# Expert rows by indirect DMA, pooling means in fp32r parts, four weight pieces ahead of a pass

## The diff under test

- The normed tokens are stored in DRAM (`hn_dram`) and, from the second pass on, the rows of a pass are fetched by an indirect DMA into `g_rows`; eight transposes turn them. The first pass still gathers by `perm`.
- The sum over the experts lies in DRAM (`sum_dram`). An indirect DMA with addition scatters the gated rows of the pass before; empty slots go to spare rows. The last pass is added by four fp32 products with `pickT`.
- The row numbers come from four small products of `pick` with the token numbers and gates (`slots_of`) and a few GpSimd steps.
- The means are fp32r products of two token parts with fp32r bands, the third token block padded with zeros; the projections behind them are plain fp32 products straight from the raw weights.
- Filler matmuls stand in four places; `M_LEAD` goes from 2 to 4.

```diff
-    M_LEAD = 2
+    M_LEAD = 4
+        hn_dram = nc.dram_tensor("hn_dram", (SEQ, D), F32).ap()
+        sum_dram = nc.dram_tensor("sum_dram", (SEQ + P, D), F32).ap()
...
@@ sync
+            sp.wait_ge(scattered, 16 * n_pass)
+            sp.dma_start(racc[:, :, :], sum_dram[0:SEQ, :].rearrange("(a p) d -> p a d", p=P)).then_inc(sum_in, 16)
...
@@ gpsimd
+            with pool.Fori(0, n_pass) as t:
+                after(y_done, 2 * t + 2)
+                pool.indirect_dma_start(sum_dram[:, :], bass.IndirectOffsetOnAxis(ap=put[0:CAP, 0:1], axis=0), y_rows[0:CAP, :],
+                                        None, compute_op=ALU.add).then_inc(scattered, 16)
+                after(scattered, 16 * t + 16)
+                after(slots_copied, t + 1)
...
+                pool.tensor_copy(slot_gate, next_slots[:, 2:3]).then_inc(slots_held, 1)
...
+                after(slots_copied, t + 2)
+                pool.tensor_copy(take[:, :], next_slots[:, 0:1]).then_inc(pool_step, 1)
+                after(pool_step, 5 * t + 6)
+                after(gath_ready, TT * t + TT)
+                pool.indirect_dma_start(g_rows[0:CAP, :], None, hn_dram[:, :],
+                                        bass.IndirectOffsetOnAxis(ap=take[0:CAP, 0:1], axis=0)).then_inc(rows_in, 16)
...
@@ scalar
-            def y_high(t):
-
+            def y_out(t):
                 act.wait_ge(sub_done, Q_MOE + PASS_S * (t + 1))
-                act.wait_ge(slot_gate_done, 1 + t + 1)
+                act.wait_ge(slots_held, t + 1)
+                act.wait_ge(scattered, 16 * t + 16)
                 for h in range(2):
-                    nc.scalar.activation(y_hi[0:CAP, 512 * h:512 * h + 512], ps[0:CAP, 4 + h, :], ACT.Copy,
-                                         scale=slot_gate[0:CAP]).then_inc(y_hi_done, 1)
+                    nc.scalar.activation(y_rows[0:CAP, 512 * h:512 * h + 512], ps[0:CAP, 4 + h, :], ACT.Copy,
+                                         scale=slot_gate[0:CAP]).then_inc(y_done, 1)
...
@@ tensor, start
+                    for t, part in enumerate((tok_hi, tok_lo)):
+                        mm(ps[:, c, 0:NS], part[:, 0, f], band_r[:, g + wide, OLD:T], start=(t == 0), stop=False)
+                        mm(ps[:, c, P - OLD:NS], part[:, 1, f], band_r[:, g, 0:T - P], start=False, stop=False)
+                        last = mm(ps[:, c, 2 * P - OLD:NS], part[:, 2, f], band_r[:, g, 0:R], start=False,
+                                  stop=(t == 1 and not wide))
...
+                        last = mm(ps[:, 2 * g + m, 0:NS], raw_sub(g // 2)[:, col:col + P], pooled_n[:, 2 * g + k, :],
+                                  start=k == 0, stop=k == 1)
...
@@ tensor, passes
+            def turn_rows():
+                for b in range(2):
+                    for k in range(4):
+                        c = 4 * b + k
+                        last = nc.tensor.transpose(ps[:, G_BANK[0] + b, k * CAP:(k + 1) * CAP], g_rows[0:CAP, c * P:(c + 1) * P],
+                                                   ident[0:CAP, 0:CAP])
+                    last.then_inc(gath_ready, 1)
...
-                    if s == 0:
-                        combine(t)
                     if s == 2:
-                        for tt in range(TT):
-                            nc.tensor.transpose(ps[0:CAP, 3, tt * P:(tt + 1) * P], pick[:, tt, :], ident[:, :])
...
+                        pe.wait_ge(pick_done, t + 2)
+                        pe.wait_ge(slots_copied, t + 1)
+                        slots_of(t + 1)
                     if s >= 1:
                         down(s - 1)
                 turn_hidden(STEPS - 1)
-                pe.wait_ge(pick_done, t + 2)
-                gather()
+                pe.wait_ge(rows_in, 16 * t + 16)
+                turn_rows()
                 down(STEPS - 1)
-            combine(n_pass)
...
+            for tt in range(TT):
+                for h in range(2):
+                    pe.wait_ge(y_done, 2 * n_pass + h + 1)
+                    mm(ps[:, (6, 0)[tt] + h, :], pickT[0:CAP, tt, :], y_rows[0:CAP, 512 * h:512 * h + 512],
+                       start=True, stop=True).then_inc(comb_ready, 1)
```

More of the change, by code:

```diff
@@ L160, in build_encoder @@
         over = place("over", region(32), [P, ROUNDS - 1], F32)
+        token_id = place("token_id", region(32), [P, TT, 2], F32)
+        next_slots = place("next_slots", region(32), [P, 3], F32)
+        slot_work = place("slot_work", region(32), [P, 2], F32)
+        spare_row = place("spare_row", region(32), [P, 1], F32)
+        take = place("take", region(32), [P, 1], U32)
+        put = place("put", region(32), [P, 1], U32)
         npass = place("npass", region(32), [P, 1], I32)
@@ L190, in build_encoder @@
         tok_inverse = sem("tok_inverse")
-        tok_n_act = sem("tok_n_act")
-        tok_n_dve = sem("tok_n_dve")
+        tok_pad = sem("tok_pad")
+        tok_hi_done = sem("tok_hi_done")
+        tok_lo_done = sem("tok_lo_done")
+        band_r_done = sem("band_r_done")
+        pooled_n_done = sem("pooled_n_done")
+        proj_ready = sem("proj_ready")
         tok_turned = sem("tok_turned")
@@ L249, in build_encoder @@
         pickT_done = sem("pickT_done")
-        slot_gate_done = sem("slot_gate_done")
-        y_hi_done = sem("y_hi_done")
-        y_lo_done = sem("y_lo_done")
+        y_done = sem("y_done")
+        ids_done = sem("ids_done")
+        hn_stored = sem("hn_stored")
+        sum_stored = sem("sum_stored")
+        slots_ready = sem("slots_ready")
+        slots_cleared = sem("slots_cleared")
+        slots_copied = sem("slots_copied")
+        pool_step = sem("pool_step")
+        pool_went_on = sem("pool_went_on")
+        rows_in = sem("rows_in")
+        scattered = sem("scattered")
+        slots_held = sem("slots_held")
+        last_pick = sem("last_pick")
+        sum_in = sem("sum_in")
         comb_ready = sem("comb_ready")
@@ L450, in _ @@
                                           base=0, pattern=[[1, T]], channel_multiplier=-1))
-            pool.wait_ge(bands, made[0])
-            banded(pool.affine_select(out=band[:, wide, OLD:OLD + 1], in_=band[:, wide, OLD:OLD + 1], compare_op=ALU.not_equal,
-                                      fill=1.0 / (OLD + 1) - 1.0, base=OLD, pattern=[[0, 1]], channel_multiplier=-1))
+                if i == wide:
+                    pool.wait_ge(bands, made[0])
+                    banded(pool.affine_select(out=band[:, wide, OLD:OLD + 1], in_=band[:, wide, OLD:OLD + 1],
+                                              compare_op=ALU.not_equal, fill=1.0 / (OLD + 1) - 1.0, base=OLD,
+                                              pattern=[[0, 1]], channel_multiplier=-1))
+                pool.wait_ge(bands, made[0])
+                pool.tensor_copy(band_r[:, i, :], band[:, i, :]).then_inc(band_r_done, 1)
             assert made[0] == N_BANDS
@@ new lines, in _ @@
+            for tt in range(TT):
+                pool.iota(token_id[:, tt, 0:1], pattern=[[0, 1]], base=P * tt, channel_multiplier=1,
+                          allow_small_or_imprecise_dtypes=True).then_inc(ids_done, 1)
+            pool.memset(token_id[:, :, 1:2], 1.0).then_inc(ids_done, 1)
+            pool.wait_ge(ids_done, 2 + TT)
+            pool.tensor_copy(put[:, :], spare_row[:, :]).then_inc(pool_step, 1)
+            pool.wait_ge(hn_done, 2 * TT)
+            pool.dma_start(hn_dram.rearrange("(a p) d -> p a d", p=P), hn[:, :, :]).then_inc(hn_stored, 16)
@@ new lines, in _ @@
+            pool.wait_ge(racc_done, 2 * TT)
+            pool.dma_start(sum_dram[0:SEQ, :].rearrange("(a p) d -> p a d", p=P), racc[:, :, :]).then_inc(sum_stored, 16)
+            pool.dma_start(sum_dram[SEQ:SEQ + P, :], y_rows[:, :]).then_inc(sum_stored, 16)
+            pool.wait_ge(hn_stored, 16)
+            pool.wait_ge(sum_stored, 32)
+            pool.wait_ge(pool_step, 1)
+            pool.wait_ge(arena_zero, 1)
+            pool.wait_ge(route_done, 1)
+            n_pass = pool.value_load(npass[0:1, 0:1], min_val=E, max_val=ROUNDS * E)
@@ L494, in root, with residual_hi @@
                                      scale=1.0 / D).then_inc(root_done, 1)
-            def residual_hi(nn, chunks=range(KD)):
+            def residual_hi(nn, chunks):
                 gain = (DN, CN)[nn - 1]
@@ L508, in _ @@
             nc.scalar.activation(warm[:, 0:1], eps, ACT.Sqrt)
-            for a, rows in enumerate((P, P, T - 2 * P)):
+            for n, (a, rows) in enumerate(((2, T - 2 * P), (0, P), (1, P))):
                 act.wait_ge(tok_in[a], 32 if a == 0 else 16)
@@ L512, in _, with token_hi @@
                                      accum_out=tss[0:rows, a:a + 1]).then_inc(tok_squared, 1)
-                act.wait_ge(tok_squared, a + 1)
+                act.wait_ge(tok_squared, n + 1)
             nc.scalar.activation(tss, tss, ACT.Sqrt, bias=eps, scale=1.0 / D).then_inc(tok_root, 1)
-            act.wait_ge(tok_turned, 1)
```

(242 more changed lines are left out.)

98 lines of the change are left out of this document (57 added, 41 removed).

## What the kernel has to compute

```python
h = concatenate([meta, x])                                   # 272 tokens
h = h + pool_mixer(rms_norm(h, pool_norm), pool_w, scale)    # trailing means over 2, 4, 8, 16 tokens, minus the token
h = h + swiglu(rms_norm(h, dense_norm), w_gate, w_up, w_down)
h = h + conv_mixer(rms_norm(h, conv_norm), w_in, conv_k, w_out)
# experts: the best 2 of 8 per token, weighted by a softmax over their two logits
for e in range(8):
    out = out + gates[..., e:e + 1] * swiglu(h, w_gate[e], w_up[e], w_down[e])
h = h + out
return rms_norm(h, final_norm)[:, 16:]
```

## The kernel as it stood

| | |
|---|---|
| median of 3 runs | 1403.1 us (1402.36 to 1404.33) |
| profiled execution | 1403.92 us, span 1402.2 us |
| busy, share of the span | TensorE 98%, VectorE 80%, ScalarE 66%, GpSimd 2% |
| the chain that ended last | TensorE 95%, VectorE 2%, ScalarE 1% |
| DMA | 417.44 MB, mean 298 GB/s |

### Profiler output for the unedited kernel

The page is one execution under the profiler, slowest core; times in us unless marked ns, Lnnn a source line. Parts: engine busy times, 40 slices in busy tenths (PEclk is TensorE's granted clock), DMA queues, the critical chain, the costliest instruction groups (busy, mean ns, idle before and its releaser), DMA issues.

```text
span 1402.2 us, 21759 instructions
## 1 busy us (share of the span) xinstructions
PE 1374.4 (98%) x7543; PEld 1077.6 (77%) x7543; DVE 1123.7 (80%) x1229; ACT 922.1 (66%) x1067; POOL 21.4 (2%) x48
## 2 busy tenths in 40 slices
PE   8999999999989999999999999999999999999997
PEld 6999999999967767776777677677767767776775
DVE  3766664477589879888987988898899879879986
ACT  5545443343377767776776777777687777767775
POOL 2100000000000000000000000000000000000000
PEclk9999999999989999999999999999999999999999
DMA  8555555645478998999899899989989998998990
GB/s 273 182 183 179 178 182 208 199 157 186 151 254 323 368 376 321 364 367 365 321 366 376 320 362 376 362 322 364 373 320 367 375 361 316 366 382 318 356 361 30
DMA packets 205175, 417.44 MB, mean 298 GB/s; under 512 B 7556, under 2 KB 53700, under 8 KB 205140
## 3 DMA queue, kind: packets, MB, share of 16 engines
q1 hardware_dynamic: 204996, 416.44, 82.5%
q10 hardware_dynamic: 144, 0.52, 0.1%
HBM read 415.89 MB, written 1.05 MB: 297 GB/s over the span
## 4 chain that ended last, share of the span: by engine, by line
PE 95%; DVE 2%; ACT 1%; issue 1%; DMA 0%; ACTq 0%; SPq 0%; DVEq 0%
PE ps L1187 22%; PE ps L1188 22%; PE ps L1189 22%; PE ps L977 8%; PE ps L979 8%; PE ps L978 8%; PE ps L1221 1%; PE ps L1167 1%; DVE w_lo L680 1%; PE ps L1011 1%; PE ps L1178 1%; PE ps L1179 1%; ACT w_hi L488 1%; DMA tok<-x 0%; PE ps L1013 0%
## 5 line engine op out<-in xcount | busy, mean ns | idle before, releaser
L680 DVE TENSOR_TENSOR w_lo<-raw,w_hi 128x1024 fp32r<-128x1024 f32 x792 | 917.5, 1218 | 59.5 <-ACT w_hi L488 58.2
L488 ACT ACTIVATE w_hi<-raw 128x1024 fp32r<-128x1024 f32 x792 | 794.0, 1054 | 121.3 <-PE ps L1189 83.0
L1187 PE MATMUL ps<-w_hi,xg_hi 128*96 128x512 f32 x896 | 356.9, 398 | 7.3 <-DVE w_lo L680 6.0
L1189 PE MATMUL ps<-w_hi,xg_lo 128*96 128x512 f32 x896 | 353.1, 394 | 0.0
L1188 PE MATMUL ps<-w_lo,xg_hi 128*96 128x512 f32 x896 | 353.0, 394 | 0.0
L1187 PEld LDWEIGHTS ps<-w_hi,xg_hi 128*96 128x96 f32 x896 | 145.1, 162 | 69.3 <-DVE w_lo L680 9.1
L1189 PEld LDWEIGHTS ps<-w_hi,xg_lo 128*96 128x96 f32 x896 | 144.8, 162 | 63.2
L1188 PEld LDWEIGHTS ps<-w_lo,xg_hi 128*96 128x96 f32 x896 | 145.2, 162 | 59.1
L977 PE MATMUL ps<-n_hi,w_hi 128*128 128x258 f32 x656 | 188.0, 287 | 2.4 <-DVE n_lo L687 2.4
L978 PE MATMUL ps<-n_lo,w_hi 128*128 128x258 f32 x656 | 186.5, 284 | 0.0
L979 PE MATMUL ps<-n_hi,w_lo 128*128 128x258 f32 x656 | 186.3, 284 | 0.0
(11 more groups left out here) (171 smaller groups left out, 968.4 us busy)
## 6 DMA issues: line engine op xcount, KB each, us to landing
raw<-moe_w_gate SPq DMA_DIRECT2D x112, 1024.0 KB, 6.5
raw<-moe_w_up SPq DMA_DIRECT2D x112, 1024.0 KB, 7.3
raw<-moe_w_down SPq DMA_DIRECT2D x112, 1024.0 KB, 7.5
raw<-dense_w_gate SPq DMA_DIRECT2D x14, 1024.0 KB, 5.0
raw<-dense_w_up SPq DMA_DIRECT2D x14, 1024.0 KB, 4.9
raw<-dense_w_down SPq DMA_DIRECT2D x14, 1024.0 KB, 4.9
raw<-conv_w_in SPq DMA_DIRECT2D x12, 1024.0 KB, 5.1
raw<-conv_w_out SPq DMA_DIRECT2D x4, 1024.0 KB, 4.8
```

The source lines that it names most:

```text
L488: nc.scalar.activation(w_hi[:, q % RING, :], raw_sub(q), ACT.Copy).then_inc(hi_done, 1)
L680: nc.vector.tensor_tensor(w_lo[:, q % RING, :], raw_sub(q), w_hi[:, q % RING, :].bitcast(F32), ALU.subtract).then_inc(lo_done, 1)
L1187: mm(o, tok_hi, wh, start=first, stop=False)
L1189: return mm(o, tok_lo, wh, start=False, stop=last_one)
```

## Expected

The prediction took TensorE to bound the kernel nearly everywhere. Passes, start, routing and end summed as 1403 - 24 - 4 - 2 + 3 = 1376 us, range 1365 to 1394.

## On the chip

The edit saved 2.3% of the run time.

The kernel takes 1371.3 us (1371.0 to 1374.4, four runs) against 1403.7 before; the ratio is 0.977, with a 95% interval of 0.975 to 0.979.

A forecast was written before the change was run, and what follows sets the result against it.

The forecast's parts named there:

- What leaves TensorE in a pass is won eightfold: Eight expert passes: combine (1.9 us), shorter gather and head wait (about 1.0) leave TensorE; 3.7 us a pass, 30 in all.
- A shorter gather wins 0.9 us: Gather in each expert pass: 16 transposes, 1.9 us, become eight 96-row ones, about 1.0 us.
- The transfers hold part of it back, a pass near 121.2 us in place of 120.5: Expert passes: 120.5 us would want 375 GB/s against today's 354, so a pass near 121.2 us, 24 us less in all.
- The start wins 4 us: First mean to last feature: fp32r means from about 17 us to 6, dearer projections near 1.0 us each; net about 4 less.
- The routing saves 2 us, as the first gather no longer waits for the pass count: Routing ahead of the expert passes: saves about 2 us, as the gather no longer waits for the pass count.
- The end pays 3 us: Kernel end: four plain fp32 products near 1.8 us each replace eight at 0.23, less the split of y; about 3 more.
- The indirect transfers slow the weights: Weight stream in the passes: slowed over 3% below 354 GB/s, passes 128 us, kernel about 1430; chance of slower 0.09.

## Afterwards

### Why the prediction came out right, and where its steps were off

The main cause is TensorE's own time in the eight passes. TensorE bounds a pass, and a pass went from 124.2 to 121.05 us; the eight passes together are 24.0 of the 29.5 us between the two traces. With eight products of 512 columns put back where the combine (adding a pass's outputs to the sum) stood, a pass took 122.93 us and the kernel 1386.0 us instead of 1371.3: the combine alone was worth 13 to 15 us, over two fifths of the gain. The rest of a pass: the wait at its head, a gap of 1.24 us between two products where 0.23 is normal, is gone (with two weight pieces made ahead in place of four it came back, and the pass took 1.19 us more); the boundary, from the transposes of the hidden rows to the next product, went from 2.00 to 1.74 us; the row numbers cost 0.62 us where turning `pick` cost 0.50. By these, 1.88 + 1.01 + 0.26 - 0.12 = 3.03 us, against 3.15 measured; with 1.19 for the wait it is 3.21.

Point by point:

- **What leaves TensorE in a pass is won eightfold: right.** Expected were 1.9 us for the combine and 1.0 for the wait at the head; measured were 1.88, and 1.01 by the gap (1.19 by the run with two pieces). The wait had stood at the head of seven passes, not eight.
- **A shorter gather wins 0.9 us: mis-sized, it won 0.26.** The 16 old transposes had covered ScalarE and VectorE while they split the last hidden rows; the eight new ones are too short for it, and TensorE now waits 0.59 us. The prediction priced the shorter gather and did not ask what the longer one had hidden. (Its three terms, 1.9, 0.9 and 1.0, make 3.8 a pass, where it carried 3.7.)
- **The transfers hold part of it back, a pass near 121.2 us in place of 120.5: the size held by luck, the reason did not hold.** At 370 GB/s the list of TensorE's waits names no transfer, products added to a pass were paid in full, and without the scatter a pass still took 121.06 us. The new wait of 0.59 us at the boundary is what kept the pass at 121.05, and it happened to be about as large as the reserve for the transfers.
- **The start wins 4 us: mis-sized, it was 9.0.** The means came out as expected, 5.8 us of TensorE's time. The projections were priced at 16 us, near 1.0 us for each plain fp32 product, and took 6.8. That is the price at half pace: a plain fp32 mean of the same width took 1.02 us in the kernel before (12.94 to 13.96 us), and a projection took 0.42 here. The fillers lift the pace: in the kernel before they alone brought the means from 17.1 to 9.5 us and the time down by 5.3 us; without them the changed kernel took 1377.6 us in place of 1371.3, and the means ran at a granted clock of 0.50, which is 1.2 of 2.4 GHz, while TensorE was busy 7.69 of 7.70 us.
- **The routing saves 2 us, as the first gather no longer waits for the pass count: the reason held, the amount came only in part.** That wait of 2.00 us is gone, and the gather starts 7.36 us behind the last product of the convolution in place of 9.24. But the row numbers now come between the gather and the first expert product, which stands 13.92 us behind that product in the profiled execution, against 14.26 before: 0.3 us won. In three other traces of the changed kernel in nearly the same form, whose first gather ran at full clock, it is 12.41. The rest of the 1.5 us in this stretch is a piece of half pace in the dense layer that the kernel before had and this one has not (1.2 us), and belongs to the start.
- **The end pays 3 us: it paid 5.0.** The four fp32 products took 6.9 us as priced, but at a granted clock of 0.54; left out were the making of the last `pick` and its turn, for which TensorE waited 2.19 and 0.65 us. The longer wait is a price of the four pieces made ahead: VectorE works on them first, and with two pieces the wait for `pick` was gone.
- **The indirect transfers slow the weights: did not happen.** The scatter landed 9.1 us after its issue (median), the gather of rows 7.3 us, with half a pass or more to spare, and taking the scatter out moved nothing (1370.9 against 1371.3 us).

The Trainium skill, in "DMA: Bandwidth & Descriptors", section Specifications, gives about 358 GB/s as the limit of HBM for one core, half of what a stack has for its two. By that figure the 44 MB of a pass would take about 123 us, an estimate worked out from that page. This kernel runs on one core, and it went past that share: 370 GB/s were held over 242 us here, and the measurement decides.

On the pace of the first layer, the Trainium skill, in "TensorE: Matmul & The Clock Gate", section "What's actually happening", says that TensorE's clock has two states, 1.2 and 2.4 GHz, and follows how busy it has been. The half and full pace of the same products here agree with the two states. Being busy was not enough by itself: the means without the fillers stayed at half clock while TensorE was busy for 7.69 of 7.70 us.

The medians lie 32.4 us apart and the traces 29.5, as the profiled execution was about 3 us longer than the other three. The traces with two pieces ahead, without the fillers of the first layer and with the products put back show the first gather at 1.97 us and a granted clock of 1.00, in place of 3.63 us and 0.54, and a first pass shorter by 1.5 us (the added products set aside). That makes 3.2 us, so the clock around the routing probably makes that difference; it was not tried by itself.

### What to carry to other kernels

Before a product is made shorter, look at what runs beside it: the time it covered becomes the next wait. Read a price only from rows at the clock at which the new instruction will run, since the same plain fp32 means took 17.1 us at the start of the kernel before and 9.5 behind a few fillers. A DMA share of 1.0 is no proof of a limit: look whether the bounding engine waits for a transfer at all. And what is made ahead for the next pass is also made behind the last one, where it can stand in the way.

### What the runs showed of the hardware

- TensorE can be busy without a break and stay at half clock. With no fillers the changed kernel's means ran so at a granted clock of 0.50 for 7.7 us, while with them 28 filler instructions took 5.77 us, most of them 0.21 us apart and the last ones 0.11, and the 16 transposes behind them took 1.97 us in place of 3.35.
- The granted clock of the records can read full at the start where the durations tell half: the kernel before shows 1.00 between 10.7 and 27.9 us, where its means took 17.1 us, against 9.5 behind the fillers. There the duration of like instructions tells the pace.
- Eight indirect scatters with addition, of 96 rows of 4 KB, beside a weight stream of 370 GB/s left the pass within 0.01 us of what it takes without them (121.05 and 121.06 us).
